# A hybrid conv/attention block on eight cores: the inverse root of the MLP's norm is applied to the results of the first projection instead of its inputs

## The chip, the cores and the metric

The kernel runs on the 8 cores of one Trainium2 chip, each with its own tokens and a full copy of the weights; the cores do not talk to each other. A core has TensorE (PE, matmuls), VectorE (DVE), ScalarE (ACT), GpSimd (POOL) and SyncE (SP, here the issuer of DMAs), each with a queue of its own that it works off in program order, and semaphores between them. The metric is the device time of the slowest core in microseconds (us).

## The reference

A two-layer backbone over 512 latent tokens (8 rows of 64) and 256 context tokens, width 1024. Layer 0 mixes by a gated short convolution, layer 1 by neighbourhood attention; both end in an MLP with squared ReLU. The part that matters here is layer 0:

```python
def rmsnorm(x, g):
    inv = lax.rsqrt(jnp.mean(x * x, axis=-1, keepdims=True) + RMS_EPS)
    return (x * inv) * g

def modulate(h, shift, scale):
    return h * (1.0 + scale) + shift

x = x + gt1 * y                                     # y: output of the convolution mixer
x = x + gt2 * (jnp.square(jax.nn.relu(
        modulate(rmsnorm(x, norm2_g[0]), sh2, sc2) @ w1)) @ w2)
```

The same is done for the context tokens with terms of their own (sh, sc, gt from c_ctx). The terms come from SiLU(c) @ ada_w + b. All data is float32.

## The kernel before

Each core holds 440 tokens (184 latent with their neighbours in TOK's first part, LK, and 256 of the context), channels on the 128 partitions, so a row block k of the 1024 channels is one [128, 440] tile and there are KT = 8 of them. Every weight matrix is cut into **units** of [128, 1024]; a unit gives one block of 128 output channels (narrow_units). Float32 precision is kept with two halves: a weight unit becomes w_hi (WH, rounded by ScalarE, split_hi) and w_lo (WL, the rest, by VectorE, split_lo), the activations h_hi/h_lo (HH, HL) or g_hi/g_lo (GH, GL); a unit takes 8 x 3 matmuls: hi x hi and lo x hi in turn, then hi x w_lo. Four split buffers hold the units in work; AHEAD = 3, so that in unit u's place ScalarE and VectorE split unit u + 3.

The stages by unit: convolution input (0 to 23), convolution output (24 to 31, U_CONV_OUT), first MLP (32 to 95, U_MLP0) in four chunks of 8 units of w1 and 8 of w2, then the second layer. Its first MLP runs like this:
- During the output convolution VectorE adds each finished unit to x_kept (X; residual), ScalarE squares it (square), VectorE adds up the squares (add_square).
- norm(1): TensorE sums over the channels by ones (mean_squares), ScalarE takes the root, VectorE the reciprocal on a diagonal (inverse), TensorE spreads it over all partitions (inverse_rows), with filling matmuls between (keep_busy). Then VectorE and ScalarE make, block by block, normed = x * scale_terms * inverse (T1), h_hi = normed + shift, h_lo.
- The first two units (the event "pair") are done together, each block as soon as it is ready; the others alone.
- A w1 unit ends in PSUM: ScalarE takes relu, then two squares (g_hi rounded, relu2 in full), GpSimd makes g_lo = relu2 - g_hi. The first w2 unit of a chunk takes its blocks as they become ready (g_hi, g_lo), VectorE adds each w2 unit to x_kept.

Beside this VectorE works off the **conditioning products** (ada_product): products of the tiles of ada_w with SiLU(c), ada_per_unit(u) of them in the place of unit u, two in each place of the first eight w1 units, then one, and two where u is a multiple of 4; all are used up only near the end of this MLP. Order on each engine is the order of its code: every engine walks the same list EVENTS and issues its part of each. For a w1 unit, ScalarE's part is split_hi(u + 3) and then mlp0(u); VectorE's is split_lo(u + 3), then the products. PSUM has 8 banks, of which units use 0 to 5 in turn; who frees a bank is in bank_plan.

## Time and profile before

| | us |
|---|---|
| runs before | 816.55, 741.78, 749.87; median 749.87 |
| profiled execution | 730.06 |
| its slowest core, first to last instruction | 727.9 |
| spans of the eight cores | 722.8 to 727.9 |
| output convolution (TensorE) | 160.0 to 203.0 |
| pair of first MLP units ready | 221.7 |
| w1 units of chunk 0, then first w2 unit | to 250.5, to 255.3 |

Times in the trace are us from the start of the span. A row of the timeline gives start, duration, engine, line and operation, output<-input with shapes, and how often it came in a row; in brackets the idle time before it and what ended it. The matmuls overlap, so their starts, not their durations, tell TensorE's pace.

### The profile page before, as it was taken

How to read it: one execution, taken by the hardware profiler on the slowest of the kernel's cores; microseconds unless marked ns; L12 is line 12 of the kernel's file. 1: busy time of each engine (PE TensorE's matmuls, PEld its weight loads, DVE VectorE, ACT ScalarE, POOL GpSimd, SP SyncE). 2: the span in 40 equal slices, each digit the busy share in tenths (PEclk: the TensorE clock that was granted, in tenths of full speed). 3: DMA queues.
4: the chain of work that ended last, by engine and by line, in shares of the span. 5: the costliest groups of instructions: out<-in, count | busy, mean ns of one | idle time of the engine just before them, and what ended most of it. 6: DMA issues, size and time to landing. Idle time of an engine off the chain costs nothing.

```text
span 727.9 us, 9555 instructions; the slowest of 8 cores (722.8 to 727.9 us)
## 1 busy us (share of the span) xinstructions
PE 712.3 (98%) x3636; PEld 590.8 (81%) x3636; DVE 444.5 (61%) x743; ACT 257.6 (35%) x405; POOL 62.5 (9%) x53
## 2 busy tenths in 40 slices
PE   7999999998999999999999999999999999999997
PEld 7678989887969999999999999999777698764334
DVE  3638999999769997567756775565581343330002
ACT  4643332242336522452245323542341333221111
POOL 0000100013003300120012101210020000000000
PEclk8999999999999999999999999999999999999999
DMA  8998768977505775547567777653129871399993
GB/s 238 328 339 246 210 199 249 279 210 235 183 30 151 227 258 181 182 159 206 170 201 237 258 258 248 219 187 122 63 89 305 278 254 59 105 331 346 306 344 113
DMA packets 42828, 156.59 MB, mean 215 GB/s; under 512 B 4640, under 2 KB 5152, under 8 KB 42656
## 3 DMA queue, kind: packets, MB, share of 16 engines
q1 hardware_dynamic: 42496, 155.11, 67.5%
q0 software_dynamic: 144, 0.75, 0.4%
q8 instruction: 29, 0.48, 0.3%
q10 hardware_dynamic: 144, 0.13, 0.1%
q14 instruction: 15, 0.12, 0.0%
HBM read 155.71 MB, written 0.26 MB: 214 GB/s over the span
## 4 chain that ended last, share of the span: by engine, by line
PE 71%; DMA 3%; DVE 2%; issue 1%; ACT 0%; POOL 0%; DVEq 0%; ACTq 0%; POOLq 0%
PE ps L700 32%; PE ps L704 16%; PE ps L741 8%; PE ps L732 6%; PE ps L715 3%; DMA raw_w<-wts 3%; PE ps L747 2%; PE ps L676 1%; DVE normed L1203 1%; PE ps L815 1%; PE ps L799 1%; DVE h_lo L1212 1%; PE ps L640 1%; PE ps L805 0%; POOL g_lo L543 0%
## 5 line engine op out<-in xcount | busy, mean ns | idle before, releaser
L1093 DVE TENSOR_TENSOR w_lo<-raw_own,w_hi 128x1024 fp32r<-128x1024 f32 x105 | 138.9, 1325 | 64.6 <-ACT w_hi L872 63.8
L700 PE MATMUL ps<-h_hi,w_hi 128*128 128x440 f32 (+1 forms) x464 | 170.0, 366 | 0.0
L700 PE MATMUL ps<-h_lo,w_hi 128*128 128x440 f32 (+1 forms) x464 | 168.8, 364 | 0.0
L1108 DVE CUSTOM_DVE_ANT_0 ada_products<-ada_tiles,silu_rows 128x1024 f32<-128x1024 f32 x128 | 165.4, 1292 | 3.7 <-DMA ada_tiles<-adas 1.4
L872 ACT ACTIVATE w_hi<-raw_own 128x1024 fp32r<-128x1024 f32 x105 | 109.7, 1052 | 130.1 <-PE ps L704 113.4
L704 PE MATMUL ps<-h_hi,w_lo 128*128 128x440 f32 (+1 forms) x464 | 103.6, 365 | 0.3 <-DVE w_lo L1093 0.3
L700 PE MATMUL ps<-g_hi,w_hi 128*128 128x440 f32 x280 | 102.4, 366 | 0.0
L700 PE MATMUL ps<-g_lo,w_hi 128*128 128x440 f32 x280 | 102.1, 365 | 0.0
L704 PEld LDWEIGHTS ps<-h_hi,w_lo 128*128 128x128 f32 x464 | 86.5, 188 | 8.3 <-DVE w_lo L1093 2.0
L700 PEld LDWEIGHTS ps<-h_hi,w_hi 128*128 128x128 f32 x464 | 87.1, 188 | 7.5 <-issue 1.0
L700 PEld LDWEIGHTS ps<-h_lo,w_hi 128*128 128x128 f32 x464 | 87.3, 188 | 6.7 <-issue 0.2
L548 POOL TENSOR_TENSOR g_lo<-relu,g_hi 128x440 fp32r<-128x440 f32 x32 | 41.3, 1291 | 263.7 <-ACT relu L963 263.7
L704 PE MATMUL ps<-g_hi,w_lo 128*128 128x440 f32 x280 | 61.8, 362 | 0.0
L700 PEld LDWEIGHTS ps<-g_hi,w_hi 128*128 128x128 f32 x280 | 53.2, 190 | 3.7
L700 PEld LDWEIGHTS ps<-g_lo,w_hi 128*128 128x128 f32 x280 | 53.2, 190 | 3.3
L704 PEld LDWEIGHTS ps<-g_hi,w_lo 128*128 128x128 f32 x280 | 52.6, 188 | 3.6
L1261 DVE SCALAR_TENSOR_TENSOR x_kept<-ps,ada,x_kept 128x184 f32<-128x184 f32 x80 | 32.0, 441 | 32.2 <-PE ps L704 30.9
L1337 DVE SCALAR_TENSOR_TENSOR x_queries<-ps,ada,x_queries 128x64 f32<-128x64 f32 x16 | 3.4, 277 | 68.8 <-PE ps L747 68.8
L960 ACT ACTIVATE relu<-ps 128x440 f32<-128x440 f32 x32 | 17.2, 538 | 70.1 <-PE ps L704 69.1
L543 POOL TENSOR_TENSOR g_lo<-conv_g,g_hi 128x440 fp32r<-128x440 f32 x8 | 11.5, 1443 | 154.6 <-ACT g_hi L951 154.6
L951 ACT ACTIVATE g_hi<-conv_g 128x440 fp32r<-128x440 f32 x8 | 4.6, 573 | 54.0 <-DVE conv_g L1252 54.0
L895 ACT ACTIVATE h_hi<-normed,ada 128x184 fp32r<-128x184 f32 (+1 forms) x32 | 14.1, 478 | 13.7 <-DVE normed L1203 13.7
(193 smaller groups left out, 755.7 us busy)
## 6 DMA issues: line engine op xcount, KB each, us to landing
raw_own<-wts SPq DMA_DIRECT2D x120, 512.0 KB, 4.8
ada_tiles<-adas SPq DMA_DIRECT2D x80, 512.0 KB, 4.6
ada_rows<-adas SPq DMA_DIRECT2D x8, 1024.0 KB, 18.5
raw_w<-wts SPq DMA_DIRECT2D x16, 512.0 KB, 18.2
raw_h<-wts SPq DMA_DIRECT2D x14, 512.0 KB, 16.2
raw_ada<-wts SPq DMA_DIRECT2D x12, 512.0 KB, 9.6
raw_g<-wts SPq DMA_DIRECT2D x9, 512.0 KB, 13.6
raw_x<-wts SPq DMA_DIRECT2D x9, 512.0 KB, 16.5
```

The source lines that it names most:

```text
L548: pool.tensor_tensor(GL[:, s, :], AA[:, s % 2, :], GH[:, s, :].bitcast(F32), ALU.subtract).then_inc(g_lo, 1)
L700: pe.matmul(dst[:, 0:tok], narrow(WH, u)[:, k, :], act_[:, k, 0:tok], start=(k == 0 and act_ is hi), stop=False)
L704: mm = pe.matmul(dst[:, 0:tok], narrow(WL, u)[:, k, :], hi[:, k, 0:tok], start=False, stop=(k == KT - 1))
L715: mm = pe.matmul(dst[:, 0:tok], narrow(split, u)[:, k, :], act_[:, k, 0:tok], start=(k == 0 and pass_ == 0), stop=(k == KT - 1 and pass_ = ...
L732: mm = pe.matmul(bank(("v", half, t))[0:TW, :], h[:, k, t * TW:(t + 1) * TW], wide(split, u)[:, kk, :], start=(k == 0 and pass_ == 0), sto ...
L741: mm = pe.matmul(dst[kk * NQ:(kk + 1) * NQ, :], queries[:, k0 + kk, :], raw[:, kk, :], start=first, stop=last)
L747: mm = pe.matmul(dst[:, j * NQ:(j + 1) * NQ], src(j), STACK, start=True, stop=True, skip_group_check=True)
L872: act.activation(WH[:, u % SPLITS, :], RAWS[PLACE_OF[u][0]][:, :], ACT.Copy).then_inc(hi_done, 1)
L960: act.activation(RR[:, s % 2, :], bank(("unit", u))[:, 0:TOK], ACT.Relu).then_inc(act_free, 1)
L1093: dve.tensor_tensor(WL[:, u % SPLITS, :], RAWS[PLACE_OF[u][0]][:, :], WH[:, u % SPLITS, :].bitcast(F32), ALU.subtract).then_inc(lo_done, 1)
L1108: dve.tensor_tensor_reduce(JUNK[:, :], AR[:, n % ADA_SLOTS, :], CB[:, cond, :], 1.0, 0.0, ALU.mult, ALU.add, ACC[:, cond, tile:tile + 1]). ...
L1261: ins = dve.scalar_tensor_tensor(X[:, k, a:b], y[:, a:b], ADA[:, 0, cond, gate + k:gate + k + 1], X[:, k, a:b], ALU.mult, ALU.add)
```

## The change

The inverse root is one number per token and the shift one per channel, so ((x * s * inv) + shift) @ w1 = inv * ((x * s) @ w1) + shift @ w1. The changed kernel makes h = x * s (h_hi by ScalarE in scaled_hi, h_lo by VectorE in scaled_lo) right behind each residual of the output convolution; it puts the shifts of latent and context as columns 440 and 441 behind the tokens, so w1 units have 442 columns; and it works with unnormalised units in PSUM. The mean of squares and the inverse rows are computed during and after the pair, and each w1 result is multiplied by the inverse by VectorE (hidden: scaled into RX, and a copy of the two shift sums into BB), before ScalarE takes relu with the shift sum as its bias, in two parts. PSUM of w1 units is then freed by VectorE. The tiles of the conditioning products are reordered so that the scale (tiles 32 to 39) is done before the shift (24 to 31), and the output convolution's eight units have one product each instead of 2, 2, 1, 1, 1, 1, 0, 0. The value norm (norm(2)) stays as it was, under another name. The filling matmuls of norm 1 are gone.

```diff
-ADA_TILES = list(range(16, 96))
+ADA_TILES = list(range(16, 24)) + list(range(32, 40)) + list(range(24, 32)) + list(range(40, 96))
...
-        return (2, 2, 1, 1, 1, 1, 0, 0)[u - U_CONV_OUT]
+        return 1
...
-                if n:
+                if n == 2:
                     claim(("inv", n))
                     keep_busy(1, 7)
...
+                    if us[0] == U_MLP0 and k == KT // 2:
+                        mean_squares(1)
...
                 elif what == "pair":
-                    narrow_units([ev[1], ev[1] + 1], HH, HL, TOK, (hh_done, hl_done, KT))
+                    pe.wait_ge(shift_set, 2)
+                    narrow_units([ev[1], ev[1] + 1], HH, HL, TOK + 2, (hh_done, hl_done, KT))
+                    inverse_rows(1)
...
+            def scaled_hi(k):
+                act.wait_ge(*freed(("unit", U_CONV_OUT + k)))
+                act.wait_ge(am_set, 1)
+                for cond, (a, b) in enumerate(((0, LK), (LK, TOK))):
+                    ins = act.activation(HH[:, k, a:b], X[:, k, a:b], ACT.Copy, scale=AM[:, 1, cond, k:k + 1])
+                ins.then_inc(hh_done, 1)
+
+            def mlp0_norm():
+                act.wait_ge(ada_set, 3)
+                act.activation(HH[:, :, TOK:TOK + 2], ADA[:, 0, :, 24:32].rearrange("p c k -> p k c"), ACT.Copy)\
+                    .then_inc(shift_set, 1)
+                split_hi(U_MLP0 + AHEAD)
+                root(1, TW, TT)
+                act.wait_ge(inv_done, 2)
+                act.activation(INV[:, :], bank(("inv", 1))[:, 0:TOK], ACT.Copy).then_inc(act_free, 1)
...
-                    act.wait_ge(units_done, u + 1)
+                    act.wait_ge(*freed(("unit", u)))
...
-                    act.activation(RR[:, s % 2, :], bank(("unit", u))[:, 0:TOK], ACT.Relu).then_inc(act_free, 1)
-                    act.wait_ge(*freed(("unit", u)))
+                    for cond, (a, b) in enumerate(((0, LK), (LK, TOK))):
+                        ins = act.activation(RR[:, s % 2, a:b], RX[:, s % 2, a:b], ACT.Relu, bias=BB[:, s % 2, cond:cond + 1])
+                    ins.then_inc(relu_done, 1)
+                    act.wait_ge(relu_done, i * KT + s + 1)
...
+            def scaled_lo(k):
+                dve.wait_ge(hh_done, KT + k + 1)
+                for cond, (a, b) in enumerate(((0, LK), (LK, TOK))):
+                    ins = dve.scalar_tensor_tensor(HL[:, k, a:b], X[:, k, a:b], AM[:, 1, cond, k:k + 1],
+                                                   HH[:, k, a:b].bitcast(F32), ALU.mult, ALU.subtract)
+                ins.then_inc(hl_done, 1)
+
+            def mlp0_norm():
+                dve.wait_ge(shift_set, 1)
+                dve.tensor_tensor(HL[:, :, TOK:TOK + 2], ADA[:, 0, :, 24:32].rearrange("p c k -> p k c"),
+                                  HH[:, :, TOK:TOK + 2].bitcast(F32), ALU.subtract).then_inc(shift_set, 1)
+                scaled_lo(KT - 1)
+                add_square(1, KT - 2, TOK)
+                split_lo(U_MLP0 + AHEAD)
+                for op in ada_order(U_MLP0):
+                    ada_product(op)
+                inverse(1, TW, TT)
+
+            def hidden(u):
+                i, s = divmod(u - U_MLP0, 2 * KT)
+                dve.wait_ge(units_done, u + 1)
+                if i or s >= 2:
+                    dve.wait_ge(relu_done, i * KT + s - 1)
+                else:
+                    dve.wait_ge(*freed(("inv", 1)))
+                y = bank(("unit", u))
+                dve.tensor_tensor(RX[:, s % 2, :], y[:, 0:TOK], INV[:, :], ALU.mult)
+                dve.tensor_copy(BB[:, s % 2, :], y[:, TOK:TOK + 2]).then_inc(dve_free, 1)
...
                 for op in ada_order(u) if u != U_MLP0 else ():
                     ada_product(op)
...
+                    if s < KT:
+                        hidden(u)
```

How the instructions stand in a row. First VectorE in the w1 units of chunk 1, before: w_lo is the low half of a weight unit three units on, the ISA rows are a conditioning product and the read of its sum.

```order
L1093 TENSOR_TENSOR w_lo<-raw_own_115,w_hi 128x1024 [waits hi_done]
L1108 ISA ada_products,ada_sums<-ada_tiles,silu_rows 128x1024 [waits ada_in3,ada_step]
L1108 ISA ada_sums 128x1
L1112 ISA [waits ada_step]
L1093 TENSOR_TENSOR w_lo<-raw_own_110,w_hi 128x1024 [waits hi_done]
L1108 ISA ada_products,ada_sums<-ada_tiles,silu_rows 128x1024 [waits ada_in4,ada_step]
```

The same place in the changed kernel:

```order
L1128 TENSOR_TENSOR w_lo<-raw_own_118,w_hi 128x1024 [waits hi_done]
L1143 ISA ada_products,ada_sums<-ada_tiles,silu_rows 128x1024 [waits ada_in3,ada_step]
L1143 ISA ada_sums 128x1
L1147 ISA [waits ada_step]
L1281 TENSOR_TENSOR scaled<-ps,inv_rows 128x440 [waits relu_done,units_done]
L1282 COPY shift_sums<-ps 128x2
L1128 TENSOR_TENSOR w_lo<-raw_own_113,w_hi 128x1024 [waits hi_done]
```

Each w1 unit's result (scaled, and the copy that frees the bank) now stands behind the low half and the product.

ScalarE at the same place, before, one w1 unit and the high half that follows:

```order
L960 ACTIVATE relu<-ps 128x440 [waits g_lo,units_done]
L962 ACTIVATE g_hi<-relu 128x440 [waits act_free]
L963 ACTIVATE relu_78<-relu 128x440
L872 ACTIVATE w_hi<-raw_own_110 128x1024 [waits units_done,w_in_own0]
L960 ACTIVATE relu<-ps 128x440 [waits g_lo,units_done]
```

And in the changed kernel:

```order
L985 ACTIVATE relu<-scaled,shift_sums 128x184 [waits g_lo,dve_free]
L985 ACTIVATE relu<-scaled,shift_sums 128x256
L988 ACTIVATE g_hi<-relu 128x440 [waits relu_done]
L989 ACTIVATE relu_78<-relu 128x440
L880 ACTIVATE w_hi<-raw_own_113 128x1024 [waits units_done,w_in_own0]
L985 ACTIVATE relu<-scaled,shift_sums 128x184 [waits g_lo,dve_free]
```

The relu waits for VectorE's dve_free where it waited for TensorE's units_done; the high half of the next weights stands behind it and the two squares as before.

TensorE between the last output-convolution unit and the pair, before:

```order
L704 MATMUL ps<-g_hi,w_lo 128x440 x7
L648 MATMUL ps<-ones,square_sums 110x1 [waits ss_done,act_free]
L648 MATMUL ps<-ones,square_sums 110x1 x3
L640 MATMUL ps<-consts,ones 128x376 [waits dve_free]
L655 MATMUL ps<-ones,squares 110x1 [waits sq_done]
L655 MATMUL ps<-ones,squares 110x1 x3
L640 MATMUL ps<-consts,ones 128x376 x2
L667 MATMUL ps<-inv_diagonals,ones 128x110 [waits diag_done,dve_free]
L667 MATMUL ps<-inv_diagonals,ones 128x110 x3
L640 MATMUL ps<-consts,ones 128x376 x2
L715 MATMUL ps<-h_hi,w_hi 128x440 [waits lo_done,hh_done,dve_free]
L715 MATMUL ps<-h_hi,w_hi 128x440
```

In the changed kernel, the same place and then the middle of the pair:

```order
L708 MATMUL ps<-g_hi,w_lo 128x440 x7
L719 MATMUL ps<-h_hi,w_hi 128x442 [waits lo_done,dve_free,hh_done,shift_set]
L719 MATMUL ps<-h_hi,w_hi 128x442
L719 MATMUL ps<-h_hi,w_lo 128x442 x2
L719 MATMUL ps<-h_lo,w_hi 128x442 [waits hl_done]
```

```order
L719 MATMUL ps<-h_lo,w_hi 128x442 [waits hl_done]
L719 MATMUL ps<-h_lo,w_hi 128x442
L652 MATMUL ps<-ones,square_sums 110x1 [waits ss_done,act_free]
L652 MATMUL ps<-ones,square_sums 110x1 x3
L659 MATMUL ps<-ones,squares 110x1 [waits sq_done]
L659 MATMUL ps<-ones,squares 110x1 x3
L719 MATMUL ps<-h_hi,w_hi 128x442 [waits hh_done]
```

The pair follows the last output-convolution unit directly, behind shift_set, and the sums of squares stand inside it.

## Rows read from the trace of the kernel before

**Rows 1.** The page: span, and busy time, share and instructions by engine.

```profile
span 727.9 us, 9555 instructions; the slowest of 8 cores (722.8 to 727.9 us)
...
PE 712.3 (98%) x3636; PEld 590.8 (81%) x3636; DVE 444.5 (61%) x743; ACT 257.6 (35%) x405; POOL 62.5 (9%) x53
```

**Rows 2.** The chain that ended last, 196 to 262 us: start, duration, what.

```profile
203.04 0.81 DVE x_kept L1261 x2
...
221.74 3.20 PE ps L700 x16
...
250.46 4.80 PE ps L715 x24
```

**Rows 3.** ScalarE's timeline, unit 0 of chunk 1.

```profile
293.69 0.54 ACT L960 ACTIVATE relu<-ps 128x440 f32<-128x440 f32 x1 [3.66 <-PE ps L704]
294.26 0.57 ACT L962 ACTIVATE g_hi<-relu 128x440 fp32r<-128x440 f32 x1
294.74 0.56 ACT L963 ACTIVATE relu<-relu 128x440 f32<-128x440 f32 x1
295.20 1.04 ACT L872 ACTIVATE w_hi<-raw_own 128x1024 fp32r<-128x1024 f32 x1
```

**Rows 4.** VectorE's timeline behind it.

```profile
296.27 1.33 DVE L1093 TENSOR_TENSOR w_lo<-raw_own,w_hi 128x1024 fp32r<-128x1024 f32 x1 [2.57 <-ACT w_hi L872]
297.52 1.21 DVE L1108 CUSTOM_DVE_ANT_0 ada_products<-ada_tiles,silu_rows 128x1024 f32<-128x1024 f32 x1
```

**Rows 5.** VectorE's timeline in the output convolution.

```profile
184.31 0.62 DVE L1139 TENSOR_TENSOR square_sums<-square_sums,squares 128x440 f32<-128x440 f32 x1
184.84 0.80 DVE L1261 SCALAR_TENSOR_TENSOR x_kept<-ps,ada,x_kept 128x184 f32<-128x184 f32 x2
185.55 1.22 DVE L1093 TENSOR_TENSOR w_lo<-raw_own,w_hi 128x1024 fp32r<-128x1024 f32 x1
186.68 1.22 DVE L1108 CUSTOM_DVE_ANT_0 ada_products<-ada_tiles,silu_rows 128x1024 f32<-128x1024 f32 x1
```

**Rows 6.** ScalarE's timeline in the norm: two parts, 184 and 256 columns, with bias.

```profile
210.66 0.90 ACT L895 ACTIVATE h_hi<-normed,ada 128x184 fp32r<-128x184 f32 x2 [0.69 <-DVE normed L1203]
```

**Rows 7.** Groups by line and shape, VectorE: count | busy us, mean ns | idle before.

```profile
L1160 DVE TENSOR_TENSOR x_with_neighbours<-x_with_neighbours,ps 128x456 f32<-128x456 f32 x8 | 5.0, 621 | 0.0
...
L1154 DVE TENSOR_SCALAR scale_terms<-ps,scale_offsets,params 128x2 f32<-128x2 f32 x8 | 2.2, 281 | 14.6 <-PE ps L599 14.6
...
L1156 DVE TENSOR_TENSOR ada<-ps,params 128x2 f32<-128x2 f32 x8 | 1.2, 152 | 0.0
```

**Rows 8.** TensorE's timeline between the output convolution and the pair.

```profile
202.84 0.84 PE L648 MATMUL ps<-ones,square_sums 128*110 128x1 f32 x8
203.54 0.88 PE L640 MATMUL ps<-consts,ones 128*128 128x376 f32 x2
...
206.74 1.11 PE L667 MATMUL ps<-inv_diagonals,ones 110*128 110x110 f32 x8
207.69 1.44 PE L640 MATMUL ps<-consts,ones 128*128 128x376 f32 x4
```

**Rows 9.** Stretches, TensorE: length, busy (count), granted clock, DMA share, GB/s.

```profile
168.00:169.00 1.00, 1.00 (x5) 0.50 0.77 229
...
171.00:172.00 1.00, 1.00 (x5) 0.83 0.55 100
```

**Rows 10.** TensorE's timeline in that time.

```profile
168.57 0.57 PE L700 MATMUL ps<-g_lo,w_hi 128*128 128x440 f32 x1
168.94 0.57 PE L700 MATMUL ps<-g_hi,w_hi 128*128 128x440 f32 x1
```

**Rows 11.** GpSimd's timeline, unit 0 of chunk 1.

```profile
295.37 1.15 POOL L548 TENSOR_TENSOR g_lo<-relu,g_hi 128x440 fp32r<-128x440 f32 x1 [40.98 <-ACT relu L963]
```

**Rows 12.** GpSimd and VectorE in chunk 0.

```profile
233.04 2.16 POOL L548 TENSOR_TENSOR g_lo<-relu,g_hi 128x440 fp32r<-128x440 f32 x1 [3.60 <-ACT relu L963]
...
234.24 2.03 DVE L1093 TENSOR_TENSOR w_lo<-raw_own,w_hi 128x1024 fp32r<-128x1024 f32 x1
```

More of the change, by code:

```diff
@@ L224, in bank_plan @@
             if ev[1] < 3:
-                use(("inv", ev[1]), "dve", 7)
+                use(("inv", ev[1]), "act" if ev[1] == 1 else "dve", 7)
         elif what in ("pair", "unit"):
@@ L229, in bank_plan @@
                     conv = u < U_CONV_OUT
-                    w1 = u >= U_MLP0 and (u - U_MLP0) % (2 * KT) < KT
-                    use(("unit", u), "act" if (conv and u % 3 == 0) or w1 else "dve", among=6)
+                    use(("unit", u), "act" if conv and u % 3 == 0 else "dve", among=6)
                 elif u < U_Q:
@@ L313, in build @@
     AA = at("relu2", [P, 2, TOK], F32, o_t + 912)
+    RX = at("scaled", [P, 2, TOK], F32, o_t + 1832)
+    INV = at("inv_rows", [P, TOK], F32, o_t + 2752)
+    BB = at("shift_sums", [P, 2, 2], F32, o_t + 7088)
     SS = at("square_sums", [P, TOKH], F32, o_t + 4096)
@@ L388, in build @@
             "sq_done ss_done ms_done rms_done rec_done diag_done inv_done t_done hh_done hl_done xn_done")
+        relu_done, shift_set = sems("relu_done shift_set")
         u_mul, u_done, y0_done, y_done, gf_done, g_hi, a_done, g_lo = sems(
@@ L886, in root, with norm_values @@
                                bias=EPSC[0:width, 0:1], scale=1.0 / D).then_inc(act_free, 1)
-            def norm(n):
-                lat, tok, width = tokens(n)
-                root(n, width, TT)
-                layer, shift = ((0, 0), (0, 24), (1, 0))[n]
+            def norm_values():
+                root(2, TW, TT)
                 for k in range(KT):
-                    for cond, (a, b) in enumerate(((0, lat), (lat, tok))):
-                        act.wait_ge(t_done, (2 * n - 1) * KT + 2 * k + cond + 1)
-                        ins = act.activation(HH[:, k, a:b], T1[:, k % 2, a:b], ACT.Identity,
-                                             bias=ADA[:, layer, cond, shift + k:shift + k + 1])
+                    for cond, (a, b) in enumerate(((0, LK), (LK, TOK))):
+                        act.wait_ge(t_done, KT + 2 * k + cond + 1)
+                        ins = act.activation(HH[:, k, a:b], T1[:, k % 2, a:b], ACT.Identity, bias=ADA[:, 1, cond, k:k + 1])
                     ins.then_inc(hh_done, 1)
+            def scaled_hi(k):
[12 more added lines that the diff above has]
+                act.activation(INV[:, :], bank(("inv", 1))[:, 0:TOK], ACT.Copy).then_inc(act_free, 1)
             def row(k):
@@ L988, in unit @@
                         split_hi(u + AHEAD + 1)
+                    scaled_hi(u - U_CONV_OUT)
                     square(1, u - U_CONV_OUT, X[:, u - U_CONV_OUT, :], TOK, freed(("unit", u)))
@@ L1040, in _ @@
                 elif what == "norm":
-                    (norm if ev[1] < 3 else norm_queries)(ev[1])
+                    if ev[1] == 1:
+                        mlp0_norm()
+                    elif ev[1] == 2:
+                        norm_values()
+                    else:
+                        norm_queries(ev[1])
                 elif what == "pair":
@@ L1275, in unit @@
                     split_lo(split_next(u))
-                for op in ada_order(u):
+                for op in ada_order(u) if u != U_MLP0 else ():
                     ada_product(op)
@@ L1284, in unit @@
                         dve.wait_ge(ada_set, groups_done[0])
-                    if s:
-                        add_square(1, s - 1, TOK)
+                        scale_terms(1, 0, PC_N2, 32)
+                    else:
+                        scaled_lo(s - 1)
+                    if s >= 2:
+                        add_square(1, s - 2, TOK)
                     residual(u, s, 16, (xk_in, 16))
@@ L1289, in unit @@
                     i, s = divmod(u - U_MLP0, 2 * KT)
-                    if s >= KT:
+                    if s < KT:
+                        hidden(u)
+                    else:
                         if u == U_MLP0 + KT:
@@ L1417, in _ @@
                     if n == 1:
[L1418 to L1419 removed]
+                        mlp0_norm()
                     elif n == 2:
@@ L1422, in _ @@
                         scale_terms(3, 1, PC_N2 + KT, 32)
-                    if n < 3:
-                        norm(n)
+                        norm_values()
                     else:
```

49 lines of the change are left out of this document (24 added, 25 removed).

## The prediction, made before the changed kernel was timed

> **What bounds the kernel now.** I read the page's first part, then the chain that ended last, then the timelines of TensorE, VectorE, ScalarE and GpSimd around the places that the diff touches. The page gives TensorE 98% of the span, VectorE 61%, ScalarE 35% [rows 1]. The chain agrees: from 221.74 us on it is TensorE's own matmuls, 16 of them in 3.20 us (0.20 us each), 4.8 us for a unit of 24, with no gap even in the first second-projection unit of a chunk (24 in 4.80 us, from 250.46 us), which waits row by row for its input [rows 2]. Only around the norm does TensorE wait. The last output-convolution unit ends at 203.04 us and the first two MLP units, 48 matmuls worth 9.6 us, end at 221.7 us: 18.7 us, so at most 9.1 us can be won there, 1.2% of the run. More than 2% faster is out of reach for this change, whatever else happens.
>
> What is to be seen in ScalarE's and VectorE's timelines of a first-projection unit is slack and order. ScalarE takes the finished unit at once (relu at 293.69 us, two squares, then the next weight split at 295.20 us) [rows 3], VectorE then makes the low half of that weight and one product for the conditioning [rows 4]. In this kernel nothing leads back: relu waits for TensorE alone.
>
> **The transition, costed.** The change removes the normalised product and addition between the two stages and puts scaled_hi and scaled_lo beside the output convolution. VectorE's unit there becomes: low half 1.14 (1.22 less the overlap with its neighbour), one product 1.25, low half of the scaled value 0.72, sum of squares 0.53, residual 0.72, together 4.4 us [rows 4, 5] under a TensorE unit of 4.8: hidden, with 0.4 to spare. If that cover is gone, the lateness goes one for one into the start of the pair. GpSimd's addition to the bias falls into this stage too; I allow up to 0.5 us of lateness for it.
>
> After the last unit TensorE must wait for shift_set, and that is set late in both queues: residual 0.80 [rows 2], ScalarE's two scaled parts 0.90 and its square (0.57, as the square at 294.26 us) [rows 3, 6], the small copy of the shift on ScalarE and the small subtraction on VectorE, 0.2 each by the smallest operations of the groups of lines [rows 7], and the hops: 203.04 + 0.80 + 0.90 + 0.50 + 0.4 + 0.3 = 206.0 us. The filling matmuls that kept TensorE going (0.7 and more each time, from 203.54 us) are gone [rows 8], so it idles 3 us. Then 48 matmuls 9.6; the sums of squares, 0.70 for half of them [rows 8], 1.4 in all; the inverse rows 0.95 (206.74 to 207.69 us) [rows 8]. Last the clock: after two waits of together 2.3 us at 164 to 167 us it was granted at 0.50 (1.2 of 2.4 GHz) from 168 us to about 171, and matmuls started every 0.37 us instead of 0.20 [rows 9, 10]: nine of them, 1.5 us. I take 1.5 here, between 0 and 4.1 (a whole unit of 24 at half speed). Sum: 206.0 + 9.6 + 1.4 + 1.5 + 0.95 = 219.5 us for the start of the third unit, against 221.6: 2.1 us gained. The root itself (0.3) and its reciprocal lie beside the last three rows of the pair. Two more columns in 768 matmuls are 0.20 x 2/440 = 0.0009 us each, 0.7 us where TensorE is the bound.
>
> **The wait that comes in.** The results leave PSUM by VectorE (scaled, then the copy of two columns), and only then does ScalarE take relu. In VectorE's queue scaled of unit s stands behind the low half of the weights of unit s + 3 and behind the products, and that low half waits for ScalarE's high half of the same weights. In ScalarE's queue the high half for s + 4 stands behind relu and both squares of unit s, and relu waits for VectorE. So the two queues hold each other in a ring that TensorE is not in: high half, low half, products, scaled, copy, relu, square, square, next high half. Before, the ring was open at relu. One turn must be under about 4.8 us to be hidden. From the second chunk's rows:
> - relu to next high half took 1.51 (293.69 to 295.20) with one relu of 0.54 [rows 3]. Relu is now two parts with a bias, 184 and 256 columns; the nearest pair, with a bias too, is 0.90 [rows 6]: 1.51 + 0.36 = 1.87.
> - high half to low half 1.07 (295.20 to 296.27) [rows 3, 4].
> - low half to product 1.25 [rows 4]; it already meets GpSimd's g_lo, which starts 0.17 after the high half [rows 11], and will meet it in the same phase.
> - products 1.25 each: the 1.21 at 297.52 us and the short read of the sum behind it [rows 4].
> - scaled and copy until relu starts: 456 columns from PSUM took 0.621 and operations on two columns 0.15 to 0.28 [rows 7]: 0.55 + 0.20, 0.75.
> The turn is 4.94 us + 1.25 for each product: 6.2 with one, 7.45 with two. VectorE and ScalarE are idle for much of it; it is latency, not load.
>
> In chunk 0 every unit has two products. The ring starts when the inverse rows have been copied, 220.1 us, relu of unit 0 at 220.9; seven turns of 7.45 bring relu of unit 7 to 273.0. Then relu 0.93, a square 0.47, the hop to GpSimd 0.63 and g_lo 1.15: 3.15 [rows 3, 11], and the last matmul 0.3: the first second-projection unit ends at 276.5 instead of 255.3, **+21.2 us**, the gain of the transition already in it. TensorE's lead of three split units runs out on the way, near unit 6; those waits are inside the 21.2.
>
> In chunks 1 to 3 the second projection (no ring: its residual needs nothing of ScalarE) lets the splits catch up. With E the end of unit 0: relu at E + 0.9; of the seven turns one has two products, 6 x 6.2 + 7.45 = 44.7; + 3.15 + 0.3 gives E + 49.0 against E + 38.3 (8 units of 4.79: six of them from 221.74 to 250.46 us [rows 2]): **+10.7 us a chunk, +32 us**.
>
> After each of the four stalls the next unit should start at the low clock: 4 x 1.5 = **+6 us**, between 0 and 16 by the bounds above [rows 9, 10].
>
> Sum: 21 + 32 + 6 = 59 us on the profiled execution's 730.06 us (span 727.9): 789. The runs shown have a median of 749.87, 20 us above it, so I forecast 749.87 + 59 = **809 us**.
>
> **Rivals.** (a) The covers hold: VectorE and ScalarE have room, the splits stay three units ahead, and only the transition counts: 2.1 gained less 0.7 for the columns, 728.7 on the profile, 748 on the median. For it: 61% and 35% busy [rows 1]. It decides at a turn of 5.55 us: g_lo of unit 7 is wanted at E + 42.9, so relu of unit 7 at E + 39.75, seven turns after E + 0.9. With one product I have 6.2, and to get below 5.55 the two relu parts and scaled would both have to cost next to nothing. This is the case that ends not slower: 0.05. The Trainium skill (Perfetto Trace Analysis, Identifying the Most-Contended Engine) says that improving a kernel generally means improving its most-contended engine, judged by occupancy for the vector and scalar engines and by the weight loads for TensorE (81% here); by that rule work that leaves TensorE's path for engines with room is a gain, and the time is that of (a). The rule reads load; what decides here is an order, and its pieces sum to more than 5.55 us [rows 3, 4].
> (b) A weak ring: the turn is near 5.7 (scaled and copy 0.5, relu as before), one chunk pays a few us and chunk 0 about 8: 12 to 15 us, 763. Chance 0.04.
> (c) VectorE and GpSimd collide in every turn. In chunk 0 the low half took 2.03 while g_lo ran from 233.04 for 2.16 us [rows 12], against 1.33 in chunk 1 [rows 4]. 28 turns of 0.8 more: +22, 831. The ring lets GpSimd start while VectorE is idle, waiting for the high half, which speaks against it. Chance 0.12. The Trainium skill (SBUF — State Buffer, Who interferes with whom) states an exclusive lock between a VectorE instruction with two SBUF inputs and a GpSimd one that reads SBUF, the first to start holding it; by that rule the low half ends only its own length after g_lo, some 0.1 more a turn than I took, +3 us.
> (d) The gain outweighs everything and the run is over 2% faster: excluded by the 9.1 us above, 0.01 for what I don't see.
>
> **How the numbers follow.** The ring as costed has 0.78. Its bounds: the turn by 0.2 either way (scaled and copy 0.62 + 0.28 or 0.50 + 0.15, relu parts overlapping or not), 28 turns, 6 us; clock 0 to 16 around 6; the transition 2. Low 59 - 6 - 6 - 2 = 45, high 59 + 6 + 10 + 2 = 77, with (c) 99. On the two lower runs shown, 741.78 and 749.87, that is 787 to 849; I give 782 to 845. A measurement of this kernel can tell about 2%, 15 us, from no change. Slower by over 2%: ring and (c), and the weak end of (b), 0.92; within 2%: (a) and the rest of (b), 0.07; faster 0.01.
>
> **What would show it.** In the changed profile: relu's starts 6.2 us apart in chunks 1 to 3 and 7.5 in chunk 0, not 4.8; VectorE idle before w_lo, released by ScalarE's w_hi, and ScalarE idle before relu, released by shift_sums, in the same turn; TensorE idle before the ready-waiting matmuls on g_hi and g_lo, some 11 us a chunk, 20 in chunk 0; the pair ending near 218.5 us after a 3 us wait; half clock after each wait. The forecast is wrong if TensorE shows no wait at the first second-projection unit, or if relu's starts stay 4.8 us apart: then (a) holds. If the starts are 7 us apart with one product, (c).

## The result, and the profile after

The changed kernel takes 801.7 us (median, 799.88 to 809.56), the kernel before 741.84 beside it: a ratio of 1.0763, with an interval of 1.0687 to 1.0839. It is 7.6% or 59.9 us slower. The forecast of 809 stood on the 749.87 of the earlier runs; the rise worked out was 59 us.

The page after, in its first part and three groups (busy us, mean ns, then idle time before and its releaser):

```profile
span 799.2 us, 9652 instructions; the slowest of 8 cores (783.0 to 799.2 us)
...
PE 739.8 (93%) x3626; PEld 603.6 (76%) x3626; DVE 452.3 (57%) x792; ACT 267.3 (33%) x439; POOL 57.5 (7%) x53
...
L1128 DVE TENSOR_TENSOR w_lo<-raw_own,w_hi 128x1024 fp32r<-128x1024 f32 x105 | 134.5, 1283 | 106.7 <-ACT w_hi L880 106.1
...
L985 ACT ACTIVATE relu<-scaled,shift_sums 128x184 f32<-128x184 f32 x64 | 27.1, 471 | 120.1 <-DVE shift_sums L1282 120.1
...
L719 PE MATMUL ps<-g_hi,w_hi 128*128 128x440 f32 x40 | 17.0, 426 | 36.5 <-ACT g_hi L988 32.9
```

Beside [rows 1], VectorE and ScalarE have little more to do (7.8 and 9.7 us), and TensorE's share fell from 98% to 93%; that its busy time rose all the same, by 27.5 us, goes with a lower granted clock (0.94 on the slowest core, against 0.99). VectorE stood for 106 us before the low half, for ScalarE's high half; ScalarE stood for 120 us before relu, for VectorE's copy. They are two engines that wait for each other, neither of them full: from 217 to 255 us, in chunk 0, VectorE was busy for 22.4 and ScalarE for 14.4 of the 38 us (core 7). That is the ring.

Core 7 is read below, on both sides, since its records show the least low clock late in the run. Where TensorE waited between 200 and 600 us (total, times, longest), after:

```profile
PE ps L719 <- ACT g_hi L988: 33.0, 9, 5.3
PE ps L719 <- POOL g_lo L552: 6.7, 9, 1.0
PE ps L719 <- DVE h_lo L1263: 2.8, 1, 2.8
PE ps L704 <- ACT w_hi L880: 2.4, 1, 2.4
PE ps L719 <- issue: 2.1, 1, 2.1
```

The kernel before waited 0.7 us in that stretch. The starts of relu in chunk 0 are 217.53, 224.99, 232.45, 239.91, 247.33, 254.77, 262.19 and 269.70 us: turns of 7.45. In chunk 1 they are 315.06, 321.06, 327.25, 333.24, 340.65, 346.84, 352.82 and 358.98: turns of 6.0 to 6.2, and of 7.4 once, where there are two products. One turn of chunk 0, ScalarE and then VectorE (start, duration, what, idle before):

```profile
224.99 0.85 ACT L985 ACTIVATE relu<-scaled,shift_sums 128x184 f32<-128x184 f32 x2 [4.60 <-DVE shift_sums L1282]
...
226.81 1.04 ACT L880 ACTIVATE w_hi<-raw_own 128x1024 fp32r<-128x1024 f32 x1
232.45 0.85 ACT L985 ACTIVATE relu<-scaled,shift_sums 128x184 f32<-128x184 f32 x2 [4.61 <-DVE shift_sums L1282]
```

```profile
227.88 1.33 DVE L1128 TENSOR_TENSOR w_lo<-raw_own,w_hi 128x1024 fp32r<-128x1024 f32 x1 [2.93 <-ACT w_hi L880]
229.13 1.21 DVE L1143 CUSTOM_DVE_ANT_0 ada_products<-ada_tiles,silu_rows 128x1024 f32<-128x1024 f32 x1
...
230.39 1.23 DVE L1143 CUSTOM_DVE_ANT_0 ada_products<-ada_tiles,silu_rows 128x1024 f32<-128x1024 f32 x1
...
231.73 0.62 DVE L1281 TENSOR_TENSOR scaled<-ps,inv_rows 128x440 f32<-128x440 f32 x1
```

Read in order of time: relu 224.99, high half 226.81 (1.82 later; 1.87 expected), low half 227.88 (1.07), products 229.13 (1.25) and 230.39 (1.26), scaled 231.73 (1.34), relu 232.45 (0.72). In [rows 3, 4] ScalarE's wait before relu ended with TensorE. Now it ends with VectorE's copy, and VectorE's own wait (2.93 us) ends with ScalarE's high half, as it did.

The chain of core 7, first through the transition, then at the first second-projection units of chunks 0 and 1:

```profile
203.75 6.32 PE ps L719 x30
210.07 0.68 PE ps L652 x8
210.75 0.77 PE ps L659 x8
211.52 3.73 PE ps L719 x18
215.25 0.89 PE ps L671 x8
...
272.85 0.73 PE ps L719
273.58 5.06 PE ps L704 x16
...
362.13 0.73 PE ps L719
362.87 4.80 PE ps L704 x16
```

The third unit starts at 216.1 us, 3.8 earlier than before (219.98 on the same core). The first second-projection unit of chunk 0 ends at 273.58, against 253.50 before: 20.1 late. From there to the same point of chunk 1 are 89.3 us, where the kernel before takes 16 x 4.80 = 76.8: 12.5 more. From chunk to chunk it is the same afterwards (89.5 and 89.2 us). Behind the four waits the next 16 matmuls take 5.06, 4.80, 4.47 and 4.26 us instead of 3.20: the clock was granted at half (1.2 GHz) in the stretches behind the wait (length, busy of each engine, clock, DMA; here chunk 0):

```profile
273.00:274.00 1.00, 1.00 (x3) 0.93 (x4) 1.00 (x2) 0.32 (x1) 0.00 (x0) 0.50 0.00 0
274.00:275.00 1.00, 1.00 (x4) 0.89 (x4) 1.00 (x2) 0.74 (x1) 0.00 (x0) 0.50 0.37 49
```

The projection of the values then starts at 582.61 us instead of 523.59. From there to the end the two kernels take the same time (200.4 us on both):

```profile
523.59 1.17 PE L732 MATMUL ps<-w_hi,h_hi 128*110 128x512 f32 x4 [0.24 <-ACT h_hi L895]
```

```profile
582.61 1.15 PE L738 MATMUL ps<-w_hi,h_hi 128*110 128x512 f32 x4 [0.24 <-ACT h_hi L902]
```

The start of that row is called **the mark** below. It is given as the middle of the eight cores of the profiled run: 523.9 us before, 583.9 after. It lies ahead of the last stages, where in every one of these kernels, the one before too, some cores lose 9 to 15 us to a lower granted clock, now these and now those; that part of a time says nothing of the change. The mark comes from one execution of each kernel, whose eight cores lie 2 to 5 us apart, so a difference of 1 or 2 us between two marks is weak by itself.

### The profile page after: what moved, and what is told of

Its sections match the earlier page's. It is cut to its first block, busy times and chain, and to the rows that moved or that the text cites. A ratio compares the mean times of both kernels' runs of the same rounds, so it can differ in the third digit from the quotient of the medians.

```text
span 799.2 us, 9652 instructions; the slowest of 8 cores (783.0 to 799.2 us)
## 1 busy us (share of the span) xinstructions
PE 739.8 (93%) x3626; PEld 603.6 (76%) x3626; DVE 452.3 (57%) x792; ACT 267.3 (33%) x439; POOL 57.5 (7%) x53
## 4 chain that ended last, share of the span: by engine, by line
PE 50%; DVE 10%; ACT 10%; issue 8%; POOL 1%; DVEq 0%; ACTq 0%; POOLq 0%
PE ps L704 18%; PE ps L747 10%; PE ps L708 8%; DVE ada_products L1143 7%; PE ps L738 6%; ACT w_hi L880 4%; ACT relu L985 3%; DVE scaled L1281 2%; ACT relu L989 2%; PE ps L753 2%; PE ps L719 2%; PE ps L680 1%; PE ps L821 1%; PE ps L805 1%; POOL g_lo L552 1%
## 5 line engine op out<-in xcount | busy, mean ns | idle before, releaser
L1128 DVE TENSOR_TENSOR w_lo<-raw_own,w_hi 128x1024 fp32r<-128x1024 f32 x105 | 134.5, 1283 | 106.7 <-ACT w_hi L880 106.1
L704 PE MATMUL ps<-h_hi,w_hi 128*128 128x442 f32 (+2 forms) x464 | 171.6, 370 | 2.4 <-ACT w_hi L880 2.4
L704 PE MATMUL ps<-h_lo,w_hi 128*128 128x442 f32 (+2 forms) x464 | 170.4, 367 | 0.0
L1143 DVE CUSTOM_DVE_ANT_0 ada_products<-ada_tiles,silu_rows 128x1024 f32<-128x1024 f32 x128 | 162.6, 1270 | 3.5 <-DMA ada_tiles<-adas 1.4
L704 PE MATMUL ps<-g_hi,w_hi 128*128 128x440 f32 x280 | 106.2, 379 | 0.0
L704 PE MATMUL ps<-g_lo,w_hi 128*128 128x440 f32 x280 | 105.5, 377 | 0.0
L708 PE MATMUL ps<-h_hi,w_lo 128*128 128x442 f32 (+2 forms) x464 | 104.2, 366 | 0.2 <-DVE w_lo L1128 0.2
L704 PEld LDWEIGHTS ps<-h_hi,w_hi 128*128 128x128 f32 x464 | 88.0, 190 | 10.7 <-issue 4.0
L985 ACT ACTIVATE relu<-scaled,shift_sums 128x184 f32<-128x184 f32 x64 | 27.1, 471 | 120.1 <-DVE shift_sums L1282 120.1
L552 POOL TENSOR_TENSOR g_lo<-relu,g_hi 128x440 fp32r<-128x440 f32 x32 | 36.3, 1134 | 330.2 <-ACT relu L989 330.2
L704 PEld LDWEIGHTS ps<-g_hi,w_hi 128*128 128x128 f32 x280 | 56.3, 201 | 3.9
L719 PE MATMUL ps<-g_hi,w_hi 128*128 128x440 f32 x40 | 17.0, 426 | 36.5 <-ACT g_hi L988 32.9
L719 PEld LDWEIGHTS ps<-g_hi,w_hi 128*128 128x128 f32 x40 | 8.0, 200 | 41.4 <-ACT g_hi L988 36.4
L719 PE MATMUL ps<-g_lo,w_hi 128*128 128x440 f32 x40 | 17.7, 442 | 7.5 <-POOL g_lo L552 6.7
```

Source lines behind the costliest of these rows:

```text
L552: pool.tensor_tensor(GL[:, s, :], AA[:, s % 2, :], GH[:, s, :].bitcast(F32), ALU.subtract).then_inc(g_lo, 1)
L704: pe.matmul(dst[:, 0:tok], narrow(WH, u)[:, k, :], act_[:, k, 0:tok], start=(k == 0 and act_ is hi), stop=False)
L708: mm = pe.matmul(dst[:, 0:tok], narrow(WL, u)[:, k, :], hi[:, k, 0:tok], start=False, stop=(k == KT - 1))
L719: mm = pe.matmul(dst[:, 0:tok], narrow(split, u)[:, k, :], act_[:, k, 0:tok], start=(k == 0 and pass_ == 0), stop=(k == KT - 1 and pass_ = ...
L985: ins = act.activation(RR[:, s % 2, a:b], RX[:, s % 2, a:b], ACT.Relu, bias=BB[:, s % 2, cond:cond + 1])
L1128: dve.tensor_tensor(WL[:, u % SPLITS, :], RAWS[PLACE_OF[u][0]][:, :], WH[:, u % SPLITS, :].bitcast(F32), ALU.subtract).then_inc(lo_done, 1)
```

## Experiments

### 1. Results first

VectorE takes a first-projection unit out of PSUM before it makes the next low half and the products. Nothing else is changed.

```
             def unit(u):
                 if u < U_CONV_OUT and u % 3 == 1:
                     conv(u)
+                w1 = U_MLP0 <= u < U_V and (u - U_MLP0) % (2 * KT) < KT
+                if w1:
+                    hidden(u)
                 if u + AHEAD >= FIRST:
                     split_lo(split_next(u))
...
-                    if s < KT:
-                        hidden(u)
-                    else:
+                    if s >= KT:
```

> The changed kernel with one thing moved on VectorE: in a w1 unit's place the result (scaled, copy of the shift sums) comes first, then the low half and the products. No instruction is added or dropped. Ring theory: a ring through both queues now spans two units (low half of u + 3, products, scaled of u + 1, relu of u + 1, high half of u + 5), so 7.45 us are shared by two units, 3.7 us each, under TensorE's 4.8; the 53 us and the low clock behind the stalls go, relu starts 4.8 us apart, and the time is 739 to 745 us, level with the kernel before (741.8). Rival, load: what costs is VectorE's and ScalarE's extra work itself (0.75 and 0.36 us a unit) and the banks held until VectorE is done; it is all still there, so the time stays at 790 to 802.

750.06 us, ratio 1.0103 (1.0017 to 1.0189); the mark 531.0. The order of two pieces of VectorE's work is worth 52 of the 60 us, so the ring is the cause and not the work added, which is all still there. But the time is 7.6 us above the kernel before, and not level with it. Chunks 1 to 3 run without a wait; the rest is in chunk 0, where relu's starts are 5.15 us apart (TensorE needs 4.84). VectorE there, core 7:

```profile
224.87 0.62 DVE L1281 TENSOR_TENSOR scaled<-ps,inv_rows 128x440 f32<-128x440 f32 x1
225.41 0.15 DVE L1282 COPY shift_sums<-ps 128x2 f32<-128x2 f32 x1
225.47 1.22 DVE L1128 TENSOR_TENSOR w_lo<-raw_own,w_hi 128x1024 fp32r<-128x1024 f32 x1
226.60 1.22 DVE L1143 CUSTOM_DVE_ANT_0 ada_products<-ada_tiles,silu_rows 128x1024 f32<-128x1024 f32 x1
...
227.86 2.04 DVE L1143 CUSTOM_DVE_ANT_0 ada_products<-ada_tiles,silu_rows 128x1024 f32<-128x1024 f32 x1
...
230.02 0.62 DVE L1281 TENSOR_TENSOR scaled<-ps,inv_rows 128x440 f32<-128x440 f32 x1
```

```profile
227.58 1.24 POOL L552 TENSOR_TENSOR g_lo<-relu,g_hi 128x440 fp32r<-128x440 f32 x1 [3.91 <-ACT relu L989]
```

VectorE no longer waits at all; it is full. The second product takes 2.04 us instead of 1.22: it was issued 0.28 us after GpSimd's g_lo, which ended at 228.82, and ended itself 1.08 after that. At the first second-projection unit TensorE then waits:

```profile
249.47 0.47 PE L719 MATMUL ps<-g_lo,w_hi 128*128 128x440 f32 x1 [0.48 <-POOL g_lo L552]
252.84 0.47 PE L719 MATMUL ps<-g_hi,w_hi 128*128 128x440 f32 x1 [2.90 <-ACT g_hi L988]
254.59 0.74 PE L719 MATMUL ps<-g_lo,w_hi 128*128 128x440 f32 x1 [1.09 <-POOL g_lo L552]
```

and the next 16 matmuls take 5.65 us instead of 3.20. So 6.9 us go there.

### 2. High half first

The ring opened at its other engine: ScalarE makes the next high half before relu.

```
+                    if (u - U_MLP0) % (2 * KT) < KT:
+                        split_hi(u + AHEAD + 1)
                     mlp0(u)
```

> The changed kernel with one thing moved on ScalarE instead: in a w1 unit's place the high half of unit u + 4 comes ahead of relu of unit u (TensorE has finished u by then, which is all it needs). VectorE's order stays as in the changed kernel. Ring theory: the ring is opened at its other link and again spans two units; 739 to 747 us. If VectorE's order alone were at fault (results behind products delay the release of the bank and the chunk's last g_lo), scaled would still stand behind low half and products and most of the loss would stay: over 780 us. Load theory: 790 to 802.

750.0 us, ratio 1.006 (1.001 to 1.011); the mark 532.3. Like experiment 1, it is above what was expected. Two edits on different engines, with nothing in common but that each breaks the same circle, end within 1.3 us of each other, with the same turn of 5.15 us in chunk 0 (core 7):

```profile
230.15 0.85 ACT L985 ACTIVATE relu<-scaled,shift_sums 128x184 f32<-128x184 f32 x2 [2.29 <-DVE shift_sums L1284]
...
235.31 0.85 ACT L985 ACTIVATE relu<-scaled,shift_sums 128x184 f32<-128x184 f32 x2 [2.29 <-DVE shift_sums L1284]
```

That the loss needs both queues' orders at once is thereby shown.

### 3. The products elsewhere

The ring is left closed and made shorter: in chunks 1 to 3 the products go to the second-projection places, but for two in each unit 0 and one in units 4 and 6.

```
+        i, s = divmod(u - U_MLP0, 2 * KT)
+        if s >= KT:
+            return 1 if i == CHUNKS - 1 else 2
-        return 2 if u % 4 == 0 else 1
+        return (2, 0, 0, 0, 1, 0, 1, 0)[s]
```

> The changed kernel with the orders kept and only the conditioning products of chunks 1 to 3 spread otherwise: none in w1 places except two in place 0 and one in places 4 and 6, and in return two in each w2 place of chunks 0 to 2. Same instructions in all. Ring theory: five of the seven turns fall from 6.2 to 4.95 us, relu of unit 7 comes at E + 38.0, under the 39.75 from which it is hidden, so chunks 1 to 3 lose nothing and chunk 0 keeps its 21 us: 801.7 - 32 - 4.5 (clock after three stalls) = 765 us, between 760 and 770. Load theory: the same load, the same time, 795 to 802.

778.36 us, ratio 1.0482 (1.0401 to 1.0563); the mark 559.0, so 25 us earlier than in the changed kernel and not 36. The turns came close to what was costed. Relu's starts in chunk 1 are 316.06, 320.90, 325.75, 330.58, 336.56, 341.40, 347.59 and 352.43: 4.84 without a product, 6.0 to 6.2 with one. Yet TensorE waits in every chunk; in the last one:

```profile
515.20 0.47 PE L722 MATMUL ps<-g_hi,w_hi 128*128 128x440 f32 x1 [0.93 <-ACT g_hi L991]
516.85 0.47 PE L722 MATMUL ps<-g_lo,w_hi 128*128 128x440 f32 x1 [0.97 <-POOL g_lo L555]
```

What failed is the allowance, not the turn. The prediction (rival a) put the moment at which g_lo of unit 7 is wanted at E + 42.9, and relu of unit 7 at E + 39.75. But E + 38.3 is already the *end* of the first second-projection unit, and g_lo of unit 7 is wanted just before that end, not 4.6 us after it. A whole unit (4.8) had been added: with E + 38.1, relu is wanted at E + 34.95, and the turn that can be hidden is 4.86 us. With the right one, this kernel's seven turns (36.4 from 316.06 to 352.43) end at E + 0.9 + 36.4 + 3.45 = E + 40.75, 2.4 us late in each chunk before any low clock. The distance from chunk to chunk, by its last g_lo wait (355.58, 435.70, 516.85), is 80.1 and 81.2 us against 76.8: 3.3 and 4.4 late.

### 4. Two columns alone

The kernel before, with 442 instead of 440 columns in each first-projection matmul (`TOK + 2` in the two calls of narrow_units). The two extra columns hold whatever lay there and nobody reads their results.

> The kernel before, with 442 instead of 440 columns in the 768 matmuls of the w1 units and nothing else (the two further columns are never read). By proportion 0.9 ns a matmul, +0.7 us, not to be told from no change; each w1 unit 4.81 instead of 4.79 us. Rival: a column count that is no multiple of 4 or 8 costs more, then the w1 units' pace in the trace would be 0.21 us a matmul or slower and the time 8 us up or more.

744.64 us, ratio 1.0003 (0.9966 to 1.0041). The chain has 3.23 and 1.61 us for 16 and 8 matmuls, 4.84 a unit instead of 4.79: 1.6 us in 32 units, twice the 0.7 expected. The ratio doesn't show it; the mark (526.1) is 2.2 later than before, and 0.4 of that was there at the end of the output convolution already.

### 5. Early shift columns

Experiment 1, and the two shift columns split before the last unit's rows: on ScalarE ahead of scaled_hi(7), on VectorE ahead of the last residual.

```
+                    if s == KT - 1:
+                        shift_lo()
                     residual(u, s, 16, (xk_in, 16))
```

> The kernel of the first experiment (results first, 750.1 us), with the two shift columns split before the last conv-out unit's rows: shift_hi ahead of scaled_hi(7) on ScalarE, shift_lo ahead of the last residual on VectorE, so that the pair need not wait for them. On core 7 of the first experiment TensorE waited 2.77 us for this h_lo (L1263), and core 6 then ran the pair's first ten matmuls at half clock (0.94 us for two instead of 0.57, about 2.0 us). Theory: that wait is pure loss, since the row block k = 7 that really is late is used only 8 us after the pair's start; so 2.7 us less on every core, up to 4.7 where the clock fell: 747 us (745.5 to 748). Rival: the last row block or the bank of the pair takes the place of the wait, and the time stays at 750.

752.37 us beside 748.76 for the kernel before in this set, ratio 1.0012 (0.9956 to 1.0068); the mark 527.2, which is 3.8 earlier than in experiment 1 (2.7 to 4.7 expected). The wait at the pair shrank to 0.50 us (core 3):

```profile
202.55 0.67 PE L719 MATMUL ps<-h_hi,w_hi 128*128 128x442 f32 x2 [0.50 <-DVE h_lo L1268]
```

The ratio alone could not tell this from experiment 1; the mark does.

### 6. Matmuls in the gap

Experiment 1, with four matmuls on constants before the wait for shift_set.

```
+                    claim(("inv", 1))
+                    keep_busy(4, 7)
                     pe.wait_ge(shift_set, 2)
```

> The kernel of the first experiment, with four matmuls on constants before TensorE's wait for the shift columns, so that the engine is not idle there. Whether the low clock after that 2.8 us gap counts: if it does, the pair's first matmuls run at 0.57 us for two on all cores and the cores that ran them at 0.94 gain up to 2.0 us (748 to 749); if the slowest core pays nothing for it, 750, as the first experiment. A gain of more than 2 us, or a loss of more than 1, fits neither.

754.68 us, ratio 1.0095 (1.004 to 1.015); the mark 529.4, 1.6 earlier. In the changed kernel and in experiment 1, six cores of eight ran the beginning of the pair at half clock; in experiments 2 and 3, with the same wait of 2.7 to 2.8 us, it was three. They ran it like core 6 of experiment 1, shown here from its third group of two to the point where the clock comes back:

```profile
206.14 0.94 PE L719 MATMUL ps<-h_lo,w_hi 128*128 128x442 f32 x2
206.88 0.94 PE L719 MATMUL ps<-h_hi,w_hi 128*128 128x442 f32 x2
207.62 0.69 PE L719 MATMUL ps<-h_hi,w_lo 128*128 128x442 f32 x2
208.14 0.57 PE L719 MATMUL ps<-h_lo,w_hi 128*128 128x442 f32 x2
```

With the gap filled here, and with the gap gone in experiment 5, none of eight did. The pair's first 30 matmuls took 7.70 us on core 6 (204.50 to 212.20) and 6.15 on core 7. So the wait of 2.8 us costs its length and then, on some of the cores (23 of 40 in the five kernels that have it), some 1.6 us more; the whole time shows no gain that can be told.

### 7. Four products at the pair

Experiment 5, and chunk 0's products dealt out as 4, 2, 2, 2, 2, 2, 1, 1, two of them into VectorE's wait for the root.

```
     if u < U_MLP0 + KT:
-        return 2
+        return (4, 2, 2, 2, 2, 2, 1, 1)[u - U_MLP0]
```

> The previous kernel with early shift columns, and the 16 conditioning products of chunk 0's eight w1 places dealt out as 4, 2, 2, 2, 2, 2, 1, 1 instead of 2 in each: two more go into the 3.4 us that VectorE waits for ScalarE's root beside the pair. Theory: in the first experiment VectorE's own load, not a ring, bounds chunk 0 (5.15 us a unit against TensorE's 4.84, the second product taking 2.04 us while GpSimd makes g_lo), and TensorE pays 4.5 us of waits and 2.4 us of half clock at the first w2 unit (L704 x16 5.65 instead of 3.20). With two of the products out of the last turns the excess (7 times 0.31 = 2.2 us) is made up before the first w2 unit: waits there under 1 us, and 5 to 7 us less than the early shift columns alone: 740 to 742 us, no slower than the kernel before. Rival: the low half of w1 or the inverse comes later behind the four products and the pair's third unit waits for it: no gain, 745 to 749.

749.48 us, ratio 1.0008 (0.9957 to 1.006); the mark 524.3, so 2.9 us earlier instead of 5 to 7. TensorE still waits 0.49, 0.64 and 1.43 us (core 5) at the first second-projection unit and then has:

```profile
251.17 4.21 PE ps L704 x16
```

VectorE tells why (core 5). Unit 2 had ended on TensorE at about 218.5 us; its results were scaled at 222.65, behind two products, and the turns of 5.15 that follow never make that up:

```profile
217.98 1.33 DVE L1133 TENSOR_TENSOR w_lo<-raw_own,w_hi 128x1024 fp32r<-128x1024 f32 x1 [2.34 <-ACT w_hi L880]
...
220.49 2.04 DVE L1148 CUSTOM_DVE_ANT_0 ada_products<-ada_tiles,silu_rows 128x1024 f32<-128x1024 f32 x1
...
222.65 0.62 DVE L1289 TENSOR_TENSOR scaled<-ps,inv_rows 128x440 f32<-128x440 f32 x1
```

### 8. A short second product

Experiment 1, with the second product in the first-projection places 1 to 7 of chunk 0 over 64 of 1024 columns; the rest of these products is left out, and their sums are incomplete.

```
+                    second = U_MLP0 < u < U_MLP0 + KT and op == ops[-1]
+                    ada_product(op, 64 if second else 1024)
```

> The kernel of the first experiment, with the second conditioning product of seven w1 places in chunk 0 cut from 1024 to 64 columns (the conditioning sums of these tiles are left incomplete). Theory of VectorE's load in chunk 0: the turn falls from 5.15 us to TensorE's 4.84, the waits at the first w2 unit (4.5 us) and the half clock behind them (2.4) go but for about 1 us: 743.5 to 745.5. Rival, that latency through three engines at the end of chunk 0 and not load makes them wait: the turn falls and yet 2.9 us at g_hi stay, 748 to 750.

741.48 us, ratio 0.9964 (0.9913 to 1.0015), some 10 us below experiment 1 by the ratios, whose intervals are wide, and 6.5 by the mark (524.5), as expected (4.6 to 6.6). Three cores have it at 520 to 521, and five at 524 to 525: these ran the pair's beginning at half clock, and had also ended the output convolution 1 to 3 us later. The turn in chunk 0 fell to 4.15 us, no wait is left at the first second-projection unit, and the rival (latency and not load) is out. The short product shows what the collision is (VectorE, then GpSimd, core 5):

```profile
225.13 1.22 DVE L1143 CUSTOM_DVE_ANT_0 ada_products<-ada_tiles,silu_rows 128x1024 f32<-128x1024 f32 x1
...
226.39 1.04 DVE L1143 CUSTOM_DVE_ANT_0 ada_products<-ada_tiles,silu_rows 128x64 f32<-128x64 f32 x1
```

```profile
226.11 1.24 POOL L552 TENSOR_TENSOR g_lo<-relu,g_hi 128x440 fp32r<-128x440 f32 x1 [2.91 <-ACT relu L989]
```

64 columns take 1.04 us, and they end with g_lo (226.11 + 1.24 = 227.35); all seven such products took 1.03 to 1.04 us. The product isn't slowed in proportion to its size, it is held until GpSimd's instruction ends.

### 9. Six products at the pair

Experiment 7, with 6, 1, 1, 2, 2, 2, 1, 1: four ahead of the inverse, two behind it, one each in the places in which the backlog arose.

```
-        return (4, 2, 2, 2, 2, 2, 1, 1)[u - U_MLP0]
+        return (6, 1, 1, 2, 2, 2, 1, 1)[u - U_MLP0]
...
-                for op in ada_order(U_MLP0):
+                ops = ada_order(U_MLP0)
+                for op in ops[:4]:
                     ada_product(op)
                 inverse(1, TW, TT)
+                for op in ops[4:]:
+                    ada_product(op)
```

> The previous kernel with four products at the pair, dealt out again: six at the pair (four ahead of VectorE's inverse, two behind it, where it waited 2.92 us for the inverse rows), then 1, 1, 2, 2, 2, 1, 1 in chunk 0's other w1 places. Theory: chunk 0 is late not by the excess of a turn alone but by a backlog from its start (in the previous kernel unit 2 ended at 218.5 and its results were scaled at 222.65, behind two products), which the turns of 5.15 us never make up. With one product in the places of units 1 and 2 the backlog goes, the waits at the first w2 unit (0.49, 0.64 and 1.42 us) and the low clock behind them (about 1 us) fall to under 0.5, and the middle of the cores' most common level goes from 739.4 to 735.5 to 737 us, against 738.5 for the kernel before, a time 0.2 to 0.4% below it. Rival: the two products behind the inverse delay scaled(0), or their tiles are not yet there, and what is won in the places 1 and 2 is lost there: 739 to 741 at that level.

737.97 us, ratio **0.9915 (0.9867 to 0.9962)**: faster than the kernel before, by 0.4 to 1.3%, a difference that is clear of zero but under 2%. The mark is 520.3, 3.6 earlier than before; the middle of the most common level of core spans (the others lie some 9 us above it or 14 below) is 734.3 (735.5 to 737 expected) against 738.5. The chain of core 5 has no wait in that unit and no slow matmuls behind it:

```profile
243.31 4.81 PE ps L719 x24
248.11 3.21 PE ps L704 x16
```

| | time, us | ratio to before | mark, us |
|---|---|---|---|
| before | | 1 | 523.9 |
| changed | 801.7 | 1.0763 | 583.9 |
| 1 results first | 750.06 | 1.0103 | 531.0 |
| 2 high half first | 750.0 | 1.006 | 532.3 |
| 3 products elsewhere | 778.36 | 1.0482 | 559.0 |
| 4 = before + two columns | 744.64 | 1.0003 | 526.1 |
| 5 = 1 + early shift columns | 752.37 | 1.0012 | 527.2 |
| 6 = 1 + matmuls in the gap | 754.68 | 1.0095 | 529.4 |
| 7 = 5 + four products at the pair | 749.48 | 1.0008 | 524.3 |
| 8 = 1 + short second product | 741.48 | 0.9964 | 524.5 |
| 9 = 7 + six, dealt again | 737.97 | 0.9915 | 520.3 |

## Why the prediction was right, and where it was not

**The ring** was there as described, and opening it on either engine removes it (experiments 1 and 2). Each piece of the turn came within 0.1 us of its estimate, from [rows 3, 4, 6, 7]; the turns were 7.45 in chunk 0 (7.45 forecast) and 6.0 to 6.2 with one product (6.2). Experiment 3, with other numbers of products, gave 4.84 without one, where the same formula has 4.94, and 6.0 to 6.2 with one. That relu's start, a weight split and the products form one circle can be read from the diff and ten rows; the page's shares of busy time, from which rival (a) argued, hide it.

**Chunk 0** was costed at 21.2 us and measured at 20.1. **Chunks 1 to 3** were costed at 10.7 each and 1.5 for the clock, 12.2, and measured at 12.5, 12.7 and 12.4 (89.3, 89.5 and 89.2 against 76.8). The low clock after the four stalls took 1.9, 1.6, 1.3 and 1.1 us, 5.8 in all, against 4 x 1.5 by [rows 9, 10]. The sum was 59; the mark of core 7 moved by 59.0, the median time by 59.9. That the forecast was 809 and not 801 comes from its base alone: 749.87 for the kernel before, which ran at 741.84 beside the changed one.

**The transition** gained 3.8 us on core 7 where 2.1 was forecast, and the terms are each near: wait 2.77 (3.0), 48 matmuls 10.05 (9.6), sums 1.45 (1.4), inverse rows 0.89 (0.95). The difference is in the main the clock term of 1.5, which was not paid on this core; six of eight cores paid it. Another 0.3 is that this core ended the output convolution that much earlier.

**Wrong was the break-even of rival (a)**: "a turn of 5.55 us" should have been 4.86 by the prediction's own numbers (experiment 3), near the "about 4.8 us" that it gives for the same thing ahead of its list of pieces. It counted the first second-projection unit twice. It did not touch the forecast, whose chunk sum used E + 38.3 rightly, but it made the cover look 0.7 us thicker than it is: rival (a) was further off than it seemed, rival (b), with its turn of 5.7, would have cost 6 us in each of chunks 1 to 3 (0.9 + 39.9 + 3.45 against 38.3) and so well over 12 to 15 us in all, and experiment 3's expectation missed by 13 us.

**Rival (c)**, a collision in every turn, didn't come: inside the ring VectorE is idle when GpSimd starts, and the low half took 1.33 (227.88 us). It came when the ring was opened, in another place: the second product, 2.04 instead of 1.22. The experiments show that VectorE's load in chunk 0 with this collision, and a backlog from its first two units, make up nearly all of what experiment 1 lacked (7.6 us, or 7.1 by the mark): a second product shortened (8) took 6.5 us off the mark, two moved (7) 2.9, and two more moved and the order changed (9) another 4.0. How much of it is load and how much backlog wasn't separated. The Trainium skill (SBUF — State Buffer, Who interferes with whom) has it that the two share a pair of ports which the first to start holds for its whole instruction, when VectorE's has two SBUF inputs and GpSimd's reads SBUF; experiment 8's 64 columns in 1.04 us, ending with g_lo, agree with that. [Rows 12] are the same thing: the low half issued at 234.24 was done 1.07 after g_lo's end (233.04 + 2.16). And the load of chunk 0 could be read ahead of any run. In the kernel before, VectorE was busy for 37.3 of the 38 us from 217 to 255 us, time held by GpSimd included (core 7; length, TensorE matmul, weight load, VectorE, ScalarE, GpSimd, clock, DMA):

```profile
217.00:255.00 38.00, 37.85 (x190) 35.27 (x189) 37.32 (x45) 22.97 (x36) 13.84 (x8) 1.00 0.63 199
```

The 61% of [rows 1] is a mean over the run and hides this. So with the ring opened, chunk 0 still had no room for scaled and its copy. The prediction, which says of the ring that it is latency and not load, doesn't count this.

**No run over 2% faster**: the best version found is 0.85% faster, 6.4 us by the ratio and 3.6 by the mark, inside the 9.1 us that the transition offers [rows 2].

## What to carry to other kernels

When a change puts a second engine into a stage, write down both in-order queues for one iteration and look for a circle: if what A gives B stands behind what B gives A, the turn is the sum of all their pieces and not the larger load, and it decides as soon as it exceeds the bound engine's time per iteration. The cure is the order: drain the finished result first, prepare the next input after. Then count when the result is really wanted, by instructions from the consumer's start; and look for a place where an engine waits anyway before giving the first iterations of a stage extra work, since a backlog from there is carried to the stage's end.
